# A bidirectional S5 and conformer layer on eight cores: the input projection and the S5 set-up rearranged over the engines

### What does this kernel compute?

```python
h = rms_norm(x, mix_norm_pre)
proj = h @ w_in                                 # 512 value, 512 gate, 512 u
c = conv_val * sigmoid(conv_gate)               # then depthwise conv, width 31, layer norm, silu
a_bar = exp(lam * dt);  b_bar = ((a_bar - 1) / lam) * b
bu = einsum("blgh,gph->blgp", u, b_bar)         # 32 groups of 16 channels, 64 complex states
states = associative_scan(a_bar, bu)            # forwards and backwards
y = real(einsum("blgp,ghp->blgh", states, c_mat)) + d * u
s = gelu(y); s = s * sigmoid(s @ glu_w + glu_b)
x = x + rms_norm([c, s] @ w_out)
x = x + rms_norm(swiglu(rms_norm(x)))           # all in float32
```

### What does the change do?

- Steps 0 to 7 use plain float32: ScalarE writes the scaled weight twice (`w_s` float32, `w_hi`), and TensorE multiplies `w_s` with the raw x, one matmul per tile in place of three.
- GpSimd loses its work before the feed-forward layer, except for constants (`ccq` for all groups, -c, d). `x_lo` of steps 8 to 31 (`low_x`), both products of the imaginary `gg` and all of F go to VectorE. `w_lo` moves to later places (`low_w`).
- `pe` and `pf` are stored with the power innermost, so products read them in runs of 8 adjacent words, not at a step of 32 words.
- Two `gg` buffers, in turn.
- Responses: `ccq` (32 columns) is held in the array, `gg` moves with 128 columns, and four groups write four different 32-partition quarters of PSUM. ScalarE copies the result out (`turned`), TensorE turns it by two transposes, ScalarE lays it in `lf`. The lag-zero response is taken from two matmuls over `lf` (`lag_zero`).
- `E_AT`, `BC_AT`, the order of stores and loads on SyncE, and VectorE's list are new. Round 7 stands before the first value projection.

```diff
 DR = 4
-G_AT = (12, 17, 20, 23)
...
 ROWS_AT = (7, 8, 9, 11, 12, 13, 14, 15, 16, 18, 19, 21, 22, 23, 24, 25)
-BC_AT = (11, 17, 24, 27)
...
                       ("x", 10): (lambda: store_u(0),), ("x", 13): (lambda: store_u(1), lambda: load_u(0), lambda: load_u(1)),
-                      ("x", 15): (lambda: load_u(2), lambda: store_u(2)), ("w", 4): (lambda: load_u(3),), ("w", 6): (load_own_u,),
-                      ("w", 9): (lambda: store_u(3), lambda: load_u(4), store_responses),
-                      ("w", 11): (store_lag0,), ("w", 12): (lambda: load_u(5),), ("w", 13): (lambda: load_u(6),),
+                      ("x", 15): (lambda: load_u(2), lambda: store_u(2)), ("w", 4): (lambda: load_u(3),),
+                      ("w", 6): (load_own_u, store_responses),
+                      ("w", 7): (store_lag0, lambda: store_u(3), lambda: load_u(4), lambda: load_u(5)),
+                      ("w", 12): (lambda: load_u(6),),
                       ("w", 15): (lambda: load_toeplitz(0), lambda: load_toeplitz(1), lambda: load_u(7), lambda: load_toeplitz(2),
...
-                at = place["x", n // 2] % RAW
-                pool.wait_ge(x_hi_done[n % XR], n // XR + 1)
-                pool.tensor_tensor(x_lo[:, n % XR, :], raw[:, at, n % 2 * UB:(n % 2 + 1) * UB],
-                                   x_hi[:, n % XR, :].bitcast(F32), ALU.subtract).then_inc(x_lo_done[n % XR], 1)
...
-            for n in range(STEPS):
-                x_lo_step(n)
-                if n in G_AT:
-                    q = G_AT.index(n)
-                    pool.wait_ge(s["disc_ready"], 1)
-                    if q:
-                        pool.wait_ge(s["l_ready"], q)
-                        pool.wait_ge(s["gg_dve"], 2 * q)
-                    gg_product(pool, q, pt[:], 1, 0).then_inc(s["gg_pool"], 1)
-                    gg_product(pool, q, gg[:, 1], 0, 1).then_inc(s["gg_pool"], 1)
...
-            for q in range(2, QUARTERS):
-                pool.wait_ge(s["st_ready"], 4 * (QUARTERS + q - 2 + 1))
-                for part in range(6):
-                    f_part(pool, product_made, q, part, pt[:])
...
+            pool.memset(ccq[:], 0.0).then_inc(s["cq_zero"], 1)
+            pool.wait_ge(s["cq_zero"], 1)
+            pool.wait_ge(s["consts_in"], 48)
+            pool.tensor_scalar(cc[:, 2], cc[:, 1], -1.0, None, ALU.mult).then_inc(s["cq_ready"], 1)
+            pool.wait_ge(s["cq_ready"], 1)
+            for half, d in ((slice(0, NP_), 0), (slice(NP_, P), 1)):
+                pool.tensor_copy(ccq[half, 0, :, d], cc[half, 0]).then_inc(s["cq_ready"], 1)
+                pool.tensor_copy(ccq[half, 1, :, d], cc[half, 2]).then_inc(s["cq_ready"], 1)
+            pool.tensor_tensor(dd[:], dd[:], ident[0:H, 0:H].unsqueeze(1).broadcast_to([H, G, H]), ALU.mult)\
...
                 act.wait_ge(*((s["w_first"], 16) if n == 0 else (raw_landed[at % RAW], 16 * (at // RAW + 1))))
+                act.activation(w_s[:, i, cols], raw[:, at % RAW, cols], ACT.Copy, scale=g_mix[:, n:n + 1])\
+                    .then_inc(s["scaled_done"], 1)
                 act.activation(w_hi[:, i, cols], raw[:, at % RAW, cols], ACT.Copy, scale=g_mix[:, n:n + 1])\
                     .then_inc(whi_done[i], 1)
...
+                    if r == 1:
+                        act.wait_ge(s["l_ready"], q + 1)
+                        if q:
+                            act.wait_ge(s["lt_ready"], q)
+                        act.activation(turned[:].rearrange("p b n -> p (b n)"), ps[:, 5, 0:2 * P], ACT.Copy)\
+                            .then_inc(s["l_raw"], 1)
+            def lay_responses(q):
+                act.wait_ge(s["lt_ready"], q + 1)
+                act.activation(lf[:, q].rearrange("p f g h -> p g f h"),
+                               ps[:, 5, 2 * P:4 * P].rearrange("p (g f h) -> p g f h", g=GQ, f=2), ACT.Copy)\
+                    .then_inc(s["lf_done"], 1)
...
+                at = place["x", n // 2] % RAW
+                v.wait_ge(x_hi_done[n % XR], (n - KD) // XR + 1)
+                v.tensor_tensor(x_lo[:, n % XR, :], raw[:, at, n % 2 * UB:(n % 2 + 1) * UB],
+                                x_hi[:, n % XR, :].bitcast(F32), ALU.subtract).then_inc(x_lo_done[n % XR], 1)
+            def low_w(n):
+                i, cols = n // 2, slice(n % 2 * UB, (n % 2 + 1) * UB)
+                v.wait_ge(whi_done[i], n % 2 + 1)
+                v.wait_ge(x_used[n % XR], n // XR + 1)
+                v.tensor_tensor(w_lo[:, i, cols], w_s[:, i, cols], w_hi[:, i, cols].bitcast(F32),
+                                ALU.subtract).then_inc(split_done[i], 1)
             def expm1(o, out_pow, a):
...
-                v.sem_inc(s["gg_dve"], 1)
+                link(v.tensor_tensor(gg(q)[:, 0], gg(q)[:, 0], p2, ALU.subtract))
+                v.sem_inc(s["gg_made"], 1)
             def imaginary_products(q):
-                v.wait_ge(s["gg_pool"], 2 * q + 2)
-                tt(gg[:, 1], gg[:, 1], pt[:], ALU.add)
-                v.sem_inc(s["gg_dve"], 1)
+                link(gg_product(v, q, gg(q)[:, 1], 0, 1))
+                link(gg_product(v, q, pt[:], 1, 0))
+                link(v.tensor_tensor(gg(q)[:, 1], gg(q)[:, 1], pt[:], ALU.add))
+                v.sem_inc(s["gg_made"], 1)
+            def output_matrices(q, ri):
+                if q < 2:
+                    v.wait_ge(s["l_ready"], QUARTERS)
+                    v.wait_ge(s["et_ready"], 4 * QUARTERS)
+                else:
+                    v.wait_ge(s["st_ready"], 4 * (QUARTERS + q - 2 + 1))
+                for product in range(3 * ri, 3 * ri + 3):
+                    f_part(v, link, q, product, pt[:])
+                if ri:
+                    v.sem_inc(s["f_ready"], 1)
...
+            low_w(5)
+            low_x(11)
             rstd_diagonals(0)
+            low_w(6)
             real_products(0)
+            low_w(7)
+            low_x(12)
...
+            low_x(13)
             own_and_right_rstd()
             scale_u(0)
+            low_x(14)
+            real_products(1)
+            low_x(15)
+            imaginary_products(1)
+            low_x(16)
+            rstd_diagonals(1)
+            low_x(17)
+            real_products(2)
+            low_x(18)
+            imaginary_products(2)
+            low_x(19)
+            low_x(20)
+            scale_u(1)
+            real_products(3)
+            low_x(21)
+            imaginary_products(3)
+            low_x(22)
+            rstd_diagonals(2)
+            low_x(23)
             powers_for_f()
-            doubled_powers(range(0, 2))
-            real_products(1)
-            add_d(0)
...
+            doubled_powers(range(0, LEVELS + 1))
+            low_x(24)
             chunk_powers()
-            real_products(3)
-            add_d(2)
-            small_matrices(3)
...
+            low_x(25)
+            output_matrices(0, 0)
+            low_x(26)
+            rstd_diagonals(3)
...
-            rstd_diagonals(3)
-            fold(0)
-            fold(1, range(LEVELS - 1, LEVELS - 2, -1))
+            fold(0, range(LEVELS - 3, -1, -1))
+            low_x(28)
+            fold(1, range(LEVELS - 1, LEVELS - 3, -1))
+            low_x(29)
+            fold(1, range(LEVELS - 3, -1, -1))
+            add_d()
+            low_x(30)
+            output_matrices(0, 1)
+            low_x(31)
+            fold(2, range(LEVELS - 1, LEVELS - 3, -1))
             left_rstd()
             normalise_columns()
-            fold(1, range(LEVELS - 2, -1, -1))
             scale_u(3)
-            fold(2, range(LEVELS - 1, LEVELS - 2, -1))
+            fold(2, range(LEVELS - 3, -1, -1))
             gate_conv(0)
-            fold(2, range(LEVELS - 2, -1, -1))
+            fold(3)
...
             scan_runs(range(1, RUN // 2))
             gate_conv(2)
+            fold(4)
             gate_conv(3)
-            fold(4)
             scan_runs(range(RUN // 2, RUN))
-            for unit in range(QUARTERS + 1, UNITS):
-                fold(unit)
+            output_matrices(1, 0)
+            fold(5)
+            output_matrices(1, 1)
+            output_matrices(2, 0)
+            output_matrices(2, 1)
+            fold(6)
+            output_matrices(3, 0)
+            output_matrices(3, 1)
+            fold(7)
...
+                for g in range(GQ):
+                    quad, at = slice(2 * H * (g % 4), 2 * H * (g % 4 + 1)), g // 4 * P
+                    for ri in range(2):
+                        last = pe_.matmul(ps[quad, 5, at:at + P], flat(ccq[:, ri, GQ * q + g]), flat(gg(q)[:, ri, g]),
+                                          start=ri == 0, stop=ri == 1)
+                last.then_inc(s["l_ready"], 1)
+            def turn_responses(q):
+                pe_.wait_ge(s["l_raw"], q + 1)
+                for b in range(2):
+                    last = pe_.transpose(ps[:, 5, (2 + b) * P:(3 + b) * P], turned[:, b, :], ident[:])
+                last.then_inc(s["lt_ready"], 1)
+            def lag_zero():
+                pe_.wait_ge(s["lf_done"], QUARTERS)
```

(20 more changed lines are left out.)

253 lines of the change are left out of this document (97 added, 156 removed).

### What does the profiler show before the change?

One profiled execution on the slowest core, in us unless ns is written; L12 is line 12 of the kernel. 1 busy time (PEld: TensorE's weight loads), 2 busy tenths in 40 slices (PEclk: granted clock), 3 DMA queues, 4 the chain that ended last, 5 costly groups with the idle time before them and its releaser, 6 DMA issues.

```text
span 643.0 us, 8068 instructions; the slowest of 8 cores (631.2 to 643.0 us)
## 1 busy us (share of the span) xinstructions
PE 558.7 (87%) x3100; PEld 479.0 (74%) x3100; DVE 351.0 (55%) x631; ACT 293.7 (46%) x512; POOL 289.5 (45%) x133
## 2 busy tenths in 40 slices
PE   6883897977997989818969889997999999999996
PEld 5663776865886768717848789645999999998885
DVE  3999856667499597999999921013321122210003
ACT  3464231313174653663988436305543344435332
POOL 2355252616684000891000000004588888889981
PEclk8997865668587989958879989897999999999999
DMA  8595321155016345611001030235355555556641
GB/s 235 187 280 191 121 81 62 47 154 168 1 35 182 80 136 166 185 31 42 16 18 34 0 133 1 75 122 196 125 176 191 174 187 182 182 196 208 213 136 65
DMA packets 48309, 80.53 MB, mean 125 GB/s; under 512 B 23872, under 2 KB 29184, under 8 KB 48144
## 3 DMA queue, kind: packets, MB, share of 16 engines
q1 hardware_dynamic: 45680, 70.33, 34.5%
q10 hardware_dynamic: 2592, 9.70, 4.8%
HBM read 74.22 MB, written 5.80 MB: 124 GB/s over the span
## 4 chain that ended last, share of the span: by engine, by line
PE 52%; DVE 41%; issue 2%; ACT 2%; DMA 2%; DVEq 0%; SPq 0%
PE ps L1191 33%; DVE t L379 4%; DVE t L377 4%; PE ps L1220 4%; PE ps L1399 4%; DVE t L378 4%; DVE gg L774 3%; DVE s_sb L381 3%; PE ps L1424 2%; DVE g L366 2%; DVE sw L381 2%; PE ps L1333 2%; DVE rstd_diag L962 1%; DVE gg L366 1%; DMA raw<-in_x_units 1%
## 5 line engine op out<-in xcount | busy, mean ns | idle before, releaser
L407 POOL TENSOR_TENSOR w_lo<-raw,w_hi 128x1024 fp32r<-128x1024 f32 x66 | 158.5, 2420 | 179.0 <-ACT w_hi L496 179.0
L1191 PE MATMUL ps<-t_lo,w_hi 128*128 128x256 f32 x352 | 99.9, 284 | 0.0
L1191 PE MATMUL ps<-t_hi,w_lo 128*128 128x256 f32 x352 | 99.4, 282 | 0.0
L1191 PE MATMUL ps<-t_hi,w_hi 128*128 128x256 f32 x352 | 99.0, 281 | 0.0
L496 ACT ACTIVATE w_hi<-raw 128x1024 fp32r<-128x1024 f32 x66 | 67.2, 1054 | 32.2 <-PE ps L1191 25.6
L1353 PE MATMUL ps<-cin,diag 128*128 128x256 f32 x248 | 60.7, 407 | 14.3 <-DVE cin L1016 13.0
L442 POOL TENSOR_TENSOR x_lo<-raw,x_hi 128x512 fp32r<-128x512 f32 x32 | 50.1, 1578 | 42.8 <-ACT x_hi L504 42.4
L1353 PEld LDWEIGHTS ps<-cin,diag 128*128 128x128 f32 x248 | 50.7, 207 | 23.3 <-DVE cin L1016 13.3
L1191 PEld LDWEIGHTS ps<-t_hi,w_hi 128*128 128x128 f32 x352 | 67.1, 191 | 0.1
L1191 PEld LDWEIGHTS ps<-t_lo,w_hi 128*128 128x128 f32 x352 | 66.8, 190 | 0.0
L1191 PEld LDWEIGHTS ps<-t_hi,w_lo 128*128 128x128 f32 x352 | 66.1, 188 | 0.0
(11 more groups left out here) (206 smaller groups left out, 1122.6 us busy)
## 6 DMA issues: line engine op xcount, KB each, us to landing
raw<-in_w_units SPq DMA_DIRECT2D x87, 512.0 KB, 4.2
rows<-in_x_rows ACTq DMA_DIRECT2D x16, 512.0 KB, 3.9
raw<-in_x_units SPq DMA_DIRECT2D x15, 512.0 KB, 5.4
u_scratch<-u_st SPq DMA_DIRECT2D x16, 256.0 KB, 2.7
u_sb<-u_scratch SPq DMA_DIRECT2D x16, 256.0 KB, 3.9
m_in<-t_scratch SPq DMA_DIRECT2D x32, 64.0 KB, 2.2
x_cols<-in_x_columns ACTq DMA_DIRECT2D x1, 1152.0 KB, 5.1
xb<-in_x_own SPq DMA_DIRECT2D x2, 512.0 KB, 3.9
```

The source lines that it names most:

```text
L407: engine.tensor_tensor(w_lo[:, i % RING, :], raw[:, n % RAW, :], w_hi[:, i % RING, :].bitcast(F32), ALU.subtract).then_inc(split_done[i % ...
L1191: last = pe_.matmul(o, l, r, start=start and n == 0, stop=stop and n == 2)
```

### What were the times without the change?

| | us |
|---|---|
| median of two runs | 643.59 (643.04 to 644.14) |
| profiled execution | 644.87 |
| its span, core 6, the slowest | 643.0 |
| spans of the eight cores | 631.2 to 643.0 |

### What was expected?

VectorE was taken to bound the part up to the copy behind the scan: 322.1 instead of 370.6 us, 48.5 less. From the profiled 644.87 that leaves 596.4, and 595 after the 1.3 above the median; range 576 to 618.

### Faster or slower?

Run time went down by 10.3%.

The changed kernel takes **578.77 us** (median of 11 runs, 576.82 to 583.31); the kernel before, timed beside it, 644.45. The ratio is 0.8975, with a 95% interval of 0.8944 to 0.9006: 10% faster. The forecast was 595, with a range of 576 to 618; rival B said 577. "Difference" means the difference of two ratios times 644.5 us; each is uncertain by some 3 us. The profiled execution took 578.22 us, on a slowest core with a span of 576.4 us.

The account below looks back on a forecast made before the run.

Parts of the forecast that it names:

- rival B: Set-up responses: groups in different column tiles run side by side at full clock; matrix step 4.3 us, total 577; chance 0.13.
- copy behind the scan: VectorE's copy at the scan's end, forecast at 322.1 us instead of 370.6; the 272.4 us after it stay.
- matrix step: TensorE set-up, four times: 16 transposes and 16 response matmuls; taken as 7.5 us, between 4.3 and 11.6.
- sine: Set-up: ScalarE's sine, which VectorE's discretisation waits for; forecast ready near 25 us.
- first fold: VectorE's first fold, behind the set-up and round 1; forecast at 147.5 us, 54.9 ahead of 202.4.
- columns: Start of VectorE's columns, after the early folds; forecast at 184.4 us, 38.7 ahead.
- The cycle: Set-up: VectorE's 4.4 us, a TensorE step of 2.8 and a matrix step of 7.5; 14.7 us, or 14.3.
- Rival E: Start: the plain block or x kept raw longer starves the input buffers; total near 600; no separate chance given.
- rival A: VectorE's `gg` and F products: dense storage does not pay, they stay at 1.98 us; total 615; chance 0.12.
- GpSimd against F: Columns to scan end: scan and fold freed of GpSimd give back some 24 us; F on VectorE takes 22.5.
- C: The clock stays at 1.2 GHz through all set-up; total 632, no measurable change; chance 0.06.
- D: TensorE becomes the bound, with 1.2 GHz also from the columns on; total 703, slower; chance 0.02.

Follow-up runs that it names:

- e10: Changed kernel with all eight groups of a quarter sending response products into one column tile instead of four: ratio 0.9153.
- e2: Changed kernel with `pe` and `pf` stored as before, powers at a step of 32 words: ratio 0.9346, 602.9 us.
- e3: Changed kernel with one `gg` buffer, VectorE's products each one call later in its list: ratio 0.9092, 587.3 us.
- e8: Kernel before with only the dense storage of `pe` and `pf` added, so products read adjacent words: ratio 0.9649, 622.0 us.
- e9: Kernel before with F of the last two quarters made by VectorE ahead of its last two folds, not by GpSimd: ratio 0.9968, 644.3 us.
- e4: Changed kernel with F of the last two quarters given back to GpSimd: ratio 0.9001, 581.7 us.
- e11: Changed kernel with the 24 low parts of x made by GpSimd again: ratio 0.9084, 586.2 us.
- e6: Changed kernel with VectorE's list reordered, powers and half quarters of F moved up into its waits: median 576.9 us, ratio 0.8810.
- e5: Changed kernel with ScalarE making the sines after step 5 instead of step 6: median 572.4 us, ratio 0.8855.

### Why was the prediction right, and where it was not?

The order of the argument held: VectorE ends the part up to the copy behind the scan, and the rest stays. The likeliest case, 585 to 606, did not come: 578.8 lies 2.8 us inside the lower end of the range, which reaches so far only because it takes in rival B. B said 577, with groups side by side at full clock, and that mechanism came. That its number fits to 2 us is in part luck: its matrix step of 4.3 us was 1.2 too long, four times over, while the sine, step 16 and the stretch behind the scan came 4.3, 1.8 and 1.8 us later or longer than forecast. Step by step:

| point | forecast | B | measured |
|---|---|---|---|
| plain steps end | 37.5 | | 37.8 |
| sine for VectorE | 25 | | 29.3 |
| `pe` ready | 47.4 | | 50.2 |
| step 16 begins | 75.3 | | 77.1 |
| matrix steps end | 86.8, 101.5, 115.8, 130.1 | | 84.6, 95.4, 104.1, 112.9 |
| first fold | 147.5 | 130 | 128.4 |
| columns | 184.4 | | 164.3 |
| copy behind the scan | 322.1 | 304.5 | 302.2 |
| what follows | 272.4 | 272.4 | 274.2 |

- **The matrix step was mis-sized**: "I take 7.5", between 4.3 and 11.6. It measured 3.1, below even my lower end. (That end is itself too high: by its own terms, 2.1 for the transposes and half of 3.9 for the responses, it is about 4.1 and not 4.3.) One cause is the overlap: I let half of the responses overlap at best, since pairs that add into one bank follow each other. e10 against the changed kernel shows that all of them overlap, pairs and all. The Trainium skill, TensorEngine Tiling (Array Packing), Key Properties, says that different column tiles work in parallel; the trace agrees (1.12 against 3.68 us). It also says that a change of the mode drains the engine; no gap can be seen at 82.47 or 83.52 us.
- **The clock was the other half of that step.** I took a mean between the two levels because the stretch before stood wholly at 1.2 GHz. Afterwards the granted clock from 73 to 140 us is 0.97. In e2, with strided powers, it is 0.92 to 0.95 on cores 0, 1, 4 and 5 and 0.75 to 0.80 on the others; in e3, with one buffer, 0.92 to 0.95 but for cores 4 and 5 (0.79 and 0.80); in e10, with one tile, 0.97 to 1.00 but for cores 0 and 1 (0.80 and 0.81). The kernel before has 0.64 to 0.72, and e8 has the same. So it came neither from the tiles nor from the second buffer nor from adjacent powers alone. What raised it, and what it is worth by itself, stays open: no run takes the clock apart from the waits.
- **The cycle followed**: matrix steps came 8.7 to 10.8 us apart instead of 14.3 to 14.7. The second waited for an `x_lo` of VectorE; the third and fourth follow at TensorE's own pace, 8.75 us, for two split steps, a matrix step and the two transposes of the result. I had VectorE through with its list near 134 and waiting until 147.5; both chains reached the first fold together, at 128.3.
- **Sine and `pe`** were 4.3 and 2.8 us late on the slowest core, because a weight landed late. I had counted the reloads as waiting for the plain steps, but not the spread between cores, 22.8 to 29.8 us. Rival E came to this extent; the plain steps themselves ended at 37.8 and were not starved.
- **Prices of VectorE held.** Products over adjacent runs of eight words with a repeated operand take 1.22 us, so rival A fell; e2 puts it at +24 us, I had +20. A had most of its cost behind the first fold. Of the 32 products 18 stand ahead of it and 14 behind, and in e2 (cores 0, 1, 4 and 5) some 14 us came ahead and some 11 behind: nothing was absorbed by waits. The Trainium skill, Vector Engine (DVE) Microarchitecture Reference, section 5.2, read strictly, gave an estimate of about 1.8 us; the measurement (1.22 us for such a product, 1.99 at steps of 32 words) decides against that reading.
- **GpSimd against F**: "give back some 24, F takes 22.5" was right: e9 shows 24.5, and in the changed kernel the six half quarters of F behind the columns take 3.8 us each. e4 and e9 confirm it from both sides. This exchange is worth 0 to 3 us.
- **From columns to the copy** I had 137.7 us, and 137.9 were measured, with waits of 3.5 and 4.4 us in it where I had about 5.
- C and D would have needed the lower clock in the set-up or behind the columns. It was 0.97 there and 0.94 from 160 to 300 us.

What the parts are worth, each undone by itself: tiles 9 to 11 us, adjacent powers 24, second buffer 8, F away from GpSimd 2, the low parts away from it 7. Together some 50 of 66 us; they need not add up, as e8 shows. The plain first block was not undone by itself, nor GpSimd's share of the `gg` products; what these give is open. (In the kernel before, VectorE's second product and subtraction take 7.6 us beside GpSimd and would take 3.2 alone, by an estimate from 1.98 and 1.22 us.)

### What carries over to other kernels?

Before an element-wise operation is shared out between VectorE and GpSimd, see what VectorE's instructions cost while GpSimd runs: here each exchange was a wash or a loss (e4, e9, e11), and storage that makes both read adjacent words was worth 23 us in the kernel before by itself. Where the critical list belongs to one engine, sum its waits and look for work in the same list that is ready sooner: e6 and e5 took 16 us together without removing an instruction. When one edit takes away one chain's waits, look at when the other chain ends: here two ended within 0.02 us of each other, so that whatever made either longer was paid in full (e10, e2). When a price lies between two ends, ask of each discount by itself whether a row calls for it; I had taken off from the overlap and from the clock both, and neither was needed.
